# A layer with dilated attention and gMLP on 8 cores: v is turned one item later in each head, and v of the first head third moves behind k1

## The chip, the cores and the metric

The kernel runs on 8 cores of one Trainium2 chip, all with one program and with tokens of their own; cores 0 to 3 lie on one die, 4 to 7 on the other. No data passes between cores. The metric is the device time of the slowest core in microseconds: before the change 696.42 us, median of 3 runs (695.81 to 697.76). Less is better.

## The reference

One decoder layer is computed for a prompt of 512 tokens and for 8 samples of 8 tokens with 512 cached positions each, width 2048, in float32:

```python
q, k, v, z_b, u, v_a, z_a, g_a, g_b = project_in(x, w_in, b_in)   # x @ w_in + b_in, split by columns
q = rope(q, pos); k = rope(k, pos)
for g, (win, dil) in enumerate(((128, 1), (512, 4), (2048, 16))):  # 8 heads of 128 in each group
    outs.append(dilated_attn(q[:, :, g], k[:, :, g], v[:, :, g], win, dil))   # softmax and values
o_b = merge_dilation_groups(outs)            # weights: softmax over the groups' log-sum-exp
y_a = gelu(u) * (tril(w_s) @ layer_norm(gelu(v_a)) + b_s) * silu(z_a)         # gMLP, chunks of 128
y_b = o_b * silu(z_b)
merged = sigmoid(g_a) * (y_a @ w_o_a) + sigmoid(g_b) * (y_b @ w_o_b)
x = layer_norm(alpha * x + merged @ w_out)
```

Outputs are x of both token groups, the new rotated keys and the values, and the normalised v rows of the gMLP of the samples.

## The kernel before, in words

**Items.** All weights come as 168 items of 1 MB (`w_items`), each in two halves of 512 KB, in the order of the list `ITEMS` (line 99). An item of the input projection is one block of 128 output columns: `k(g)`, `v(g)`, `q(g)` of dilation group g for one head, or a block of zb, va, u, za. An item is wide where many tokens are needed (392 columns of tokens for k and v of group 0, 264 for va; `WIDE`, line 117) and short otherwise (136 or 72 columns). Gates, branches and output are items of another form (512 columns of weights at a time).

**Heads.** The first 144 items are 8 frames of 18 items, one for each head (`frame_items`, line 88): first the nine items of q, k and v, then nine items of other work (`REST_OF_FRAME`). In frame 0 the items 9 to 12 are zb, 13 is va; in frame 2 item 9 is va, 10 to 12 are u and 13 is va. Positions in the frame say after which item the attention steps of the head stand (line 199): scores after item 8, exponentials with item 9 (10 in head 0), the scaling by the sums with item 10 (11 in head 0), the turn of v after item 11, the turn of the weights p after 13, the weighing of the values after 15. Masking of the scores stands at the scores' position on VectorE, one item later in head 0 (`head_at`, line 210).

**One item's way.** SyncE loads a half into a ring of 4 items (`ring`, line 438). ScalarE rounds it to fp32r (`wh`, line 794), VectorE subtracts to get the rest in bf16 (`wl`, line 421, the split), both three items ahead of TensorE (`LEAD`). TensorE multiplies the high part of the weights with the high and low parts of x (lines 593, 595) and the low part with bf16 x (598) into one of three banks (`acc`). ScalarE puts the sum with its bias in place (814, 817); for short items VectorE adds the other half (971). GpSimd rotates k and q. `wh` and `wl` have room for six halves.

**The turn of v.** v comes out with its columns on partitions, and the weighing needs its tokens there. `turn_task` (TensorE) transposes vT in six pieces at line 665 into two banks of `score`: pieces 0 to 3 into bank 4, pieces 4 and 5 into bank 3. ScalarE copies them to vK (853, 856, 857). Bank 4 also takes the turned va block of the gMLP (681), which stands after the item behind each va item and is read by ScalarE at 869 and 870. Bank 3 also holds a quarter of the scores, so the second part of the turn waits until the scores have been masked (semaphore `masked`, VectorE line 993).

**What sets the order.** Nothing is scheduled by a compiler: each engine's program is a loop over items, written in its own block, and the tables decide where a step stands in every engine's loop. ScalarE reads the turn after the roundings of the same item number. SyncE stores k and v of a head (464, 467) at the turn's position plus 7, ahead of that item's weights, since its loop runs 7 items ahead.

Of the kernel before, what the change touches and what calls it, by code (L numbers as in the profile page):

```python
# [87 lines left out]
def frame_items(f):  # L88
    q, k, v = (lambda g: ("q", g, f, Q_BLOCK + 8 * g + f)), (lambda g: ("k", g, f, K_BLOCK + 8 * g + f)), (
        lambda g: ("v", g, f, V_BLOCK + 8 * g + f))  # L90
    rest = REST_OF_FRAME[f]

    first = [k(0), v(0), k(1), q(1), k(2)] if f == 0 else [k(0), k(1), q(1), k(2), v(0)]
    return first + [q(2), q(0), v(1), v(2)] + rest

ITEMS = [i for f in range(HEADS) for i in frame_items(f)]
FRAME = len(ITEMS) // HEADS  # L100
B0 = len(ITEMS)
# [94 lines left out]

POS_SCORE, POS_EXP, POS_NORM, POS_PTURN, POS_VTURN, POS_PV = 8, 9, 10, 13, 11, 15

AT_STATS = (item_no("va", 0, 3) + 2, FRAME * (LAST_VA + 1) - 1)
AT_SQRT = AT_STATS[1]
# [1069 lines left out]
```

How the kernel before makes its waits and increments, by code:

```python
        def wait_frame(engine, f, kinds):  # L393
            mine = [n for n in range(FRAME * f, FRAME * (f + 1)) if ITEMS[n][0] in kinds]
            for bank in sorted({SUM_AT[n][0] for n in mine}):
                engine.wait_ge(*put_of(max(n for n in mine if SUM_AT[n][0] == bank)))
# [4 lines left out]
        def wait_short(engine, parts):  # L402
            for by_vector in (False, True):
                if count := sum((part in SHORT_BY_VECTOR) == by_vector for part in range(parts)):
                    engine.wait_ge(x_short[by_vector], count)
# [23 lines left out]
        @block.sync  # L430
# [1 line left out]
            def weights(n):  # L432
                for half in range(2):
                    if (old := ring_before(n)) is not None:
                        sp.wait_ge(*split_of(old, half))
                    elif n >= RING:
                        sp.wait_ge(pv_done, HEADS)
                    sp.dma_start(raw(n, half), w_items[n, half]).then_inc(w_loaded[RING_AT[n][0]][half], 16)
                    if n == 0:
                        for part in X_AFTER[half]:
                            load_x(part)
# [7 lines left out]
            for n in range(RING, N_ALL):  # L449
                f, p = divmod(n, FRAME)
                if p == RING + LEAD + 3 and f < HEADS:
                    if f > 0:
                        sp.wait_ge(pv_done, f)
                    else:
                        sp.wait_ge(x_split, X_PARTS)
# [11 lines left out]
                weights(n)  # L468
            sp.wait_ge(acc_done, item_no("v", 0, HEADS - 1) + 1)
            sp.dma_start(lng[0:ROWS], ln_g).then_inc(ln_in, 16)
```

## Time and profile before

| | |
|---|---|
| three runs | 695.81, 696.42, 697.76 us |
| profiled execution, its own time | 692.91 us |
| its span (slowest core, 6) | 691.1 us |
| spans of the 8 cores | 682.2 to 691.1 us |
| TensorE busy | 656.9 us, 95% of the span |
| VectorE / ScalarE / GpSimd busy | 505.3 / 460.4 / 174.4 us |
| DMA | 195.97 MB, mean 284 GB/s |

The times in the rows below are microseconds from the span's start; "x8" is a group of eight like instructions in a row. What stands in brackets at the end of a timeline row is the idle time of that engine just before, and what ended it.
### The profile page before, as it was taken

The page shows a single profiled execution, that of the slowest core. Times are in us where ns is not written, and L with a number is a line of the kernel's source. Part 1 is how long each engine was busy: PE and PEld are TensorE (multiplying, and loading weights), DVE is VectorE, ACT ScalarE, POOL GpSimd, SP SyncE. Part 2 cuts the span into 40 slices and gives each one's busy share as a digit, 9 for nine tenths or more (in the row PEclk, how much of TensorE's full clock was granted, in tenths as well). Part 3 has the DMA queues.
Part 4 walks back from the last instruction along what each step waited for, and adds up shares of the span by engine and source line. Part 5 has one row for each costly group of instructions (what it writes and reads, how often), then busy time and mean ns, then how long its engine had stood idle before and what let it go on. Part 6 is the DMA issues. An engine that isn't in the chain of part 4 may idle for free.

```text
span 691.1 us, 12542 instructions; the slowest of 8 cores (682.2 to 691.1 us)
## 1 busy us (share of the span) xinstructions
PE 656.9 (95%) x5024; PEld 537.1 (78%) x5024; DVE 505.3 (73%) x581; ACT 460.4 (67%) x584; POOL 174.4 (25%) x151
## 2 busy tenths in 40 slices
PE   4997999999999899999999999999999999999992
PEld 2796999899998899978887689768976896655441
DVE  4797556795567558998568847975788578899877
ACT  6775865688455756577547845784579557886762
POOL 0371016610352004710442026202520253000000
PEclk9999799999999799999999999999999999999998
DMA  8999999989699876999989999998899989999993
GB/s 256 334 332 328 293 252 298 321 265 303 184 265 307 220 220 175 295 310 309 310 268 272 243 331 288 334 296 293 259 326 266 315 264 316 332 332 331 331 292 80
DMA packets 62770, 195.97 MB, mean 284 GB/s; under 512 B 13101, under 2 KB 15405, under 8 KB 62568
## 3 DMA queue, kind: packets, MB, share of 16 engines
q1 hardware_dynamic: 61416, 190.54, 88.5%
q0 software_dynamic: 1296, 4.63, 2.6%
q8 instruction: 40, 0.66, 0.4%
q14 instruction: 18, 0.15, 0.1%
HBM read 192.75 MB, written 2.39 MB: 282 GB/s over the span
## 4 chain that ended last, share of the span: by engine, by line
PE 68%; DMA 14%; DVE 8%; POOL 3%; ACT 3%; issue 2%; SPq 1%; DVEq 0%; ACTq 0%
PE acc L593 22%; PE acc L598 13%; PE acc L595 8%; DMA ring_late<-in_w_items 7%; DMA ring<-in_w_items 6%; DVE wl L421 6%; PE acc L629 5%; PE acc L630 5%; PE acc L631 5%; PE score L737 4%; ACT wh L794 3%; POOL rot L513 1%; POOL rot L514 1%; POOL qT L516 1%; PE score L673 1%
## 5 line engine op out<-in xcount | busy, mean ns | idle before, releaser
L421 DVE TENSOR_TENSOR wl<-ring,wh 128x1024 bf16<-128x1024 f32 x320 | 406.7, 1302 | 146.4 <-ACT wh L794 145.3
L794 ACT ACTIVATE wh<-ring 128x1024 fp32r<-128x1024 f32 x320 | 326.2, 1050 | 98.3 <-PE acc L598 44.8
L593 PE MATMUL acc<-xhl,wh 128*128 128x144 f32 (+3 forms) x1664 | 320.2, 305 | 12.7 <-DVE wl L421 11.7
L593 PEld LDWEIGHTS acc<-xhl,wh 128*128 128x128 f32 x1664 | 241.2, 195 | 20.2 <-DVE wl L421 10.9
L598 PE MATMUL acc<-xb,wl 128*128 128x72 bf16 (+3 forms) x1664 | 151.2, 236 | 0.0
L595 PE MATMUL acc<-xhl,wh 128*128 128x392 f32 (+1 forms) x384 | 123.6, 332 | 0.0
L598 PEld LDWEIGHTS acc<-xb,wl 128*128 128x128 bf16 x1664 | 94.9, 100 | 25.4 <-issue 6.6
L513 POOL TENSOR_TENSOR rot<-kT,sin 64x392 f32<-64x392 f32 (+1 forms) x16 | 18.1, 1129 | 240.7 <-ACT kT L814 195.9
L595 PEld LDWEIGHTS acc<-xhl,wh 128*128 128x128 f32 x384 | 75.8, 197 | 0.4 <-issue 0.2
L629 PE MATMUL acc<-wh,xhl 128*72 128x512 f32 x128 | 74.1, 579 | 0.0
L630 PE MATMUL acc<-wh,xhl 128*72 128x512 f32 x128 | 50.3, 393 | 0.0
L631 PE MATMUL acc<-wl,xb 128*72 128x512 bf16 x128 | 48.4, 378 | 0.0
L629 PE MATMUL score<-wh,xhl 128*72 128x512 f32 x64 | 34.4, 538 | 3.6 <-DVE wl L421 3.4
L513 POOL TENSOR_TENSOR rot<-qT,sin 64x72 f32<-64x72 f32 (+1 forms) x16 | 18.7, 1168 | 53.0 <-DVE qT L971 52.8
L629 PEld LDWEIGHTS acc<-wh,xhl 128*72 128x72 f32 x128 | 18.3, 143 | 14.8 <-issue 1.4
L514 POOL TENSOR_TENSOR rot<-kT,sin 64x392 f32<-64x392 f32 (+1 forms) x16 | 28.3, 1771 | 1.3
L630 PEld LDWEIGHTS acc<-wh,xhl 128*72 128x72 f32 x128 | 18.3, 143 | 9.6 <-issue 1.4
L630 PE MATMUL score<-wh,xhl 128*72 128x512 f32 x64 | 25.2, 393 | 0.0
L631 PE MATMUL acc<-wl,y 128*72 128x512 bf16 x64 | 24.2, 379 | 0.0
L631 PE MATMUL score<-wl,xb 128*72 128x512 bf16 x64 | 24.2, 378 | 0.0
L631 PEld LDWEIGHTS acc<-wl,xb 128*72 128x72 bf16 x128 | 14.2, 111 | 11.6
L794 ACT ACTIVATE wh<-ring_late 128x1024 fp32r<-128x1024 f32 x16 | 16.9, 1059 | 8.5 <-DMA ring_late<-in_w_items 8.4
(142 smaller groups left out, 625.6 us busy)
## 6 DMA issues: line engine op xcount, KB each, us to landing
ring<-in_w_items SPq DMA_DIRECT2D x320, 512.0 KB, 7.7
ring_late<-in_w_items SPq DMA_DIRECT2D x16, 512.0 KB, 16.3
cK<-in_cache_k SPq DMA_DIRECT2D x8, 448.0 KB, 7.3
cV<-in_cache_v SPq DMA_DIRECT2D x8, 448.0 KB, 8.6
xw<-in_x_t SPq DMA_DIRECT2D x8, 424.0 KB, 10.9
gates<-in_bias_gates POOLq DMA_DIRECT2D x2, 576.0 KB, 9.7
out_k<-kT SPq DMA_DIRECT2D x24, 36.0 KB, 5.8
out_v<-vT SPq DMA_DIRECT2D x24, 36.0 KB, 5.0
```

Of the source, the lines that this page charges most:

```text
L421: return nc.vector.tensor_tensor(out, src, hi.bitcast(F32), ALU.subtract)
L513: part_turned(g_.tensor_tensor(turned[top], own[bottom], table(sin, bottom), ALU.mult))
L514: part_turned(g_.tensor_tensor(turned[bottom], own[top], table(sin, top), ALU.mult))
L516: g_.tensor_tensor(own, own, turned, ALU.add).then_inc(roped, 1)
L593: mm(out, wh[:, slot, kk], upper(k), start=k == 0, stop=False)
L595: mm(out, wh[:, slot, kk], low(k), start=False, stop=False)
L598: last = mm(out[:, 0:x1.shape[-1]], wl[:, slot, kk], x1, start=False, stop=half == 1 and kk == HK - 1)
L629: mm(out, high_low(t, 0), upper, start=first and t == 0, stop=False)
L630: mm(out, high_low(t, 1), upper, start=False, stop=False)
L631: end = mm(out, short(t), rest, start=False, stop=last and t == QUAD - 1)
L737: last = mm(score[:, 0, 0:ROWS], value, pT[0:keys, t], start=t == 0, stop=t == tiles - 1)
L794: go(wh[:, s % HALVES], raw(n, half), ACT.Copy).then_inc(w_round, 1)
```

## The change

Two edits. In frame 0 the first items are k0, k1, v0 in place of k0, v0, k1, the order that the other frames have for k0 and k1. And the position of v's turn is 12 instead of 11, in all heads; it moves the transposes on TensorE, the copies of ScalarE and, since it hangs on the same number, the stores of k and v on SyncE by one item.

```diff
@@ frame_items @@
-    first = [k(0), v(0), k(1), q(1), k(2)] if f == 0 else [k(0), k(1), q(1), k(2), v(0)]
+    first = [k(0), k(1), v(0), q(1), k(2)] if f == 0 else [k(0), k(1), q(1), k(2), v(0)]
     return first + [q(2), q(0), v(1), v(2)] + rest
...
-POS_SCORE, POS_EXP, POS_NORM, POS_PTURN, POS_VTURN, POS_PV = 8, 9, 10, 13, 11, 15
+POS_SCORE, POS_EXP, POS_NORM, POS_PTURN, POS_VTURN, POS_PV = 8, 9, 10, 13, 12, 15
```

TensorE's program around the turn of head 0 before the change, from items 10 and 11 (four groups of x8 each) to the start of item 13 (264 columns):

```order
L593 MATMUL acc<-xhl,wh 128x144 x8
L598 MATMUL acc<-xb,wl 128x72 x8
L665 MATMUL score<-ident,vT 128x128 x5
L665 MATMUL score<-ident,vT 24x128
L593 MATMUL acc<-xhl,wh 128x144 x8
L598 MATMUL acc<-xb,wl 128x72 x8
L593 MATMUL acc<-xhl,wh 128x144 x8
L598 MATMUL acc<-xb,wl 128x72 x8
L593 MATMUL acc<-xhl,wh 128x264
```

And after it, the same stretch:

```order
L593 MATMUL acc<-xhl,wh 128x144 x8
L598 MATMUL acc<-xb,wl 128x72 x8
L593 MATMUL acc<-xhl,wh 128x144 x8
L598 MATMUL acc<-xb,wl 128x72 x8
L593 MATMUL acc<-xhl,wh 128x144 x8
L598 MATMUL acc<-xb,wl 128x72 x8
L665 MATMUL score<-ident,vT 128x128 x5
L665 MATMUL score<-ident,vT 24x128
L593 MATMUL acc<-xhl,wh 128x264
```

The six transposes stand behind the two halves of item 12, directly ahead of the wide item 13; in head 2 the rows are the same, with the turned va block (L681) ahead of item 11.

ScalarE's program in head 2, before the change, from the read of the turned va block (L869, L870) through items 11 and 12:

```order
L869 ACTIVATE vN<-score 128x2x128
L870 ACTIVATE vN<-score 8x128
L886 ACTIVATE sc<-sc,small 72x1560
L817 ACTIVATE ya<-acc,bias 128x72
L794 ACTIVATE wh<-ring 128x1024 x2
L853 ACTIVATE vK<-score 128x512
L856 ACTIVATE vK<-score 128x128
L857 ACTIVATE vK<-score 24x128
L817 ACTIVATE ya<-acc,bias 128x72
L794 ACTIVATE wh<-ring 128x1024 x3
```

And after it:

```order
L869 ACTIVATE vN<-score 128x2x128
L870 ACTIVATE vN<-score 8x128
L886 ACTIVATE sc<-sc,small 72x1560
L817 ACTIVATE ya<-acc,bias 128x72
L794 ACTIVATE wh<-ring 128x1024 x2
L817 ACTIVATE ya<-acc,bias 128x72
L794 ACTIVATE wh<-ring 128x1024 x2
L853 ACTIVATE vK<-score 128x512
L856 ACTIVATE vK<-score 128x128
L857 ACTIVATE vK<-score 24x128
L794 ACTIVATE wh<-ring 128x1024
```

The three copies of v stand behind the put (L817) and the two roundings (L794) of one item more; the read of the turned va block keeps its place.

## Rows read from the trace of the kernel before

**Rows 1.** Cores: span of each core and mean granted clock.
```profile
core 2: 684.9 us, clock 0.989
core 6: 691.1 us, clock 0.981
```
**Rows 2.** The page: busy time of TensorE, its clock in 40 slices, DMA in all.
```profile
PE 656.9 (95%) x5024; PEld 537.1 (78%) x5024; DVE 505.3 (73%) x581; ACT 460.4 (67%) x584; POOL 174.4 (25%) x151
PEclk9999799999999799999999999999999999999998
DMA packets 62770, 195.97 MB, mean 284 GB/s; under 512 B 13101, under 2 KB 15405, under 8 KB 62568
```
**Rows 3.** Waits of TensorE: waited for, us in total, times, longest.
```profile
PE score L665 <- DVE tops L993: 3.3, 1, 3.3
PE score L665 <- ACT vN L870: 2.1, 1, 2.1
```
**Rows 4.** Timeline of TensorE, head 0: start, us, instruction, idle before it.
```profile
59.97 1.12 PE L593 MATMUL acc<-xhl,wh 128*128 128x144 f32 x8 [1.10 <-DVE wl L421]
...
64.39 0.63 PE L665 MATMUL score<-ident,vT 128*128 128x128 f32 x4
68.30 0.66 PE L665 MATMUL score<-ident,vT 128*128 128x128 f32 x2 [3.28 <-DVE tops L993]
...
73.16 0.57 PE L593 MATMUL acc<-xhl,wh 128*128 128x264 f32 x1
...
77.90 0.37 PE L593 MATMUL acc<-xhl,wh 128*128 128x264 f32 x1
...
80.85 0.98 PE L673 MATMUL score<-ident,sc 72*128 72x72 f32 x13
```
**Rows 5.** Timeline of VectorE, head 0: last split of item 12, splits of item 13.
```profile
65.00 1.23 DVE L421 TENSOR_TENSOR wl<-ring,wh 128x1024 bf16<-128x1024 f32 x1 [0.19 <-ACT wh L794]
...
68.40 2.35 DVE L421 TENSOR_TENSOR wl<-ring,wh 128x1024 bf16<-128x1024 f32 x2
```
**Rows 6.** Timeline of TensorE and ScalarE, head 2, item 11 and the turn.
```profile
223.24 1.09 PE L593 MATMUL acc<-xhl,wh 128*128 128x144 f32 x8
...
225.39 0.43 PE L598 MATMUL acc<-xb,wl 128*128 128x72 bf16 x8
...
227.54 0.25 ACT L870 ACTIVATE vN<-score 8x128 f32<-8x128 f32 x1
...
227.93 1.51 PE L665 MATMUL score<-ident,vT 128*128 128x128 f32 x6 [2.11 <-ACT vN L870]
```
**Rows 7.** Windows of core 6, then core 2: stretch, busy us, clock, DMA share, GB/s.
```profile
228.00:232.00 4.00, 4.00 (x25) 3.92 (x26) 2.59 (x4) 4.00 (x7) 0.00 (x0) 0.50 0.77 218
...
228.00:232.00 4.00, 4.00 (x48) 3.98 (x47) 2.59 (x4) 4.00 (x9) 0.00 (x0) 1.00 0.87 234
```
**Rows 8.** Timeline: start of the scores of heads 2 and 3, core 6, then core 2.
```profile
212.22 0.88 PE L720 MATMUL score<-kT,qT 128*72 128x392 f32 x2 [0.20 <-POOL qT L516]
...
295.58 0.88 PE L720 MATMUL score<-kT,qT 128*72 128x392 f32 x2 [0.20 <-POOL qT L516]
...
211.82 0.88 PE L720 MATMUL score<-kT,qT 128*72 128x392 f32 x2 [0.20 <-POOL qT L516]
...
290.64 0.88 PE L720 MATMUL score<-kT,qT 128*72 128x392 f32 x2 [0.20 <-POOL qT L516]
```
**Rows 9.** Timeline, first third: v0 starts, split of item 2, k1, q1 start.
```profile
24.25 0.48 PE L593 MATMUL acc<-xhl,wh 128*128 128x392 f32 x1
...
27.04 1.23 DVE L421 TENSOR_TENSOR wl<-ring,wh 128x1024 bf16<-128x1024 f32 x1 [1.79 <-ACT wh L794]
...
32.66 1.31 PE L593 MATMUL acc<-xhl,wh 128*128 128x272 f32 x8
...
35.81 1.10 PE L593 MATMUL acc<-xhl,wh 128*128 128x144 f32 x8
```
**Rows 10.** Windows of core 6 near the end, columns as in rows 7.
```profile
575.00:660.00 85.00, 83.63 (x401) 49.89 (x402) 73.09 (x82) 65.41 (x75) 0.98 (x1) 1.00 1.00 327
```

## The prediction

> **What bounds the kernel now.** I read the cores first: eight cores end between 682.2 and 691.1 us, and the slowest, core 6, sets the time [rows 1]. Then the busy times: TensorE is busy for 95% of the span, and its granted clock falls below full speed in two places, slices 5 and 14 of 40 (69 to 86 us and 225 to 242 us) [rows 2]. So TensorE bounds the kernel, and time can be won only where it idles or runs at the low clock. Third, the list of waits by engine: after the start and the supply of weights, the two longest waits of TensorE stand at line 665, which is the turn of v, one for VectorE and one for ScalarE [rows 3]. Fourth, the timeline around each of them.
>
> In head 0 TensorE ends item 11 and the first four transposes and then idles 3.28 us until the scores have been masked; item 12 comes behind that, item 13 at 73.16 [rows 4]. The low clock reigns there: item 13's first half takes 4.74 us (73.16 to 77.90) and its second 2.95 (77.90 to 80.85) [rows 4]. In head 2 the turn of v wants the bank from which ScalarE is still reading the turned va block: item 11 began at 223.24 and was over by 225.8, ScalarE's read ends at 227.8, and the turn starts at 227.93 after 2.11 us of idling [rows 6]. Core 6 then has a granted clock of 0.50, while core 2 with the same wait stays at 1.00 [rows 7]. From the scores of head 2 to those of head 3 core 6 takes 295.58 - 212.22 = 83.36 us, core 2 290.64 - 211.82 = 78.82 [rows 8]: one low stretch costs 4.54 us. Behind that place the two are alike: core 6 has 691.1 - 295.58 = 395.5 us to go, core 2 684.9 - 290.64 = 394.3 [rows 1, 8]. So what is won before 295 us should arrive at the end nearly whole.
>
> **The first third of head 0.** k1 moves ahead of v0; no instruction is added. k1 takes 35.81 - 32.66 = 3.15 us and can start when k0 ends, at 24.25 [rows 9]. v0 then could start at 27.40, but its weights, item 2 in the stream, are split only at 27.04 + 1.23 = 28.27 [rows 9]: a new wait of 0.87 us, and items 3 to 9 run 0.87 us later. The cover is the supply further on: item 10 idles 1.10 us at 59.97 for weights that arrive when they arrive [rows 4]. The delay is smaller than that, so it is swallowed there; were the cover gone it would cost 0.9. A gain is bounded too: k1's weights leave the buffers sooner, which can bring forward weights that TensorE waits for at 59.97 by at most the 1.10 us waited. Bounds -1.1 and +0.9, taken 0, nearest to the row in which the wait is the longer.
>
> **The turn in head 0.** Six transposes move behind item 12, and three copies of ScalarE behind the rounding of item 15. Item 12 may start at 64.39, when item 11 has ended; its second half's split ends at 65.00 + 1.23 = 66.23, and half a short item is 1.2 us (item 11 of head 2 took 2.6 us from 223.24 to the end of its last piece, which overlaps the next item by about 0.2), so it ends near 67.5 [rows 4 to 6]. The turn then waits only for the masked scores, 68.3 as now. But VectorE, which is not helped, splits item 13 only after masking: 68.40 plus half of 2.35, that is 69.6 [rows 5]. So item 13 starts at 69.6 instead of 73.16, 3.56 us earlier: that wait is late next. If the low clock again lasts until 77.9, the 8.3 us from 69.6 hold 1.75 halves of 4.74, the rest takes 0.25 x 2.95 = 0.74, and the item ends at 78.6 instead of 80.85: **2.2 us** gained. If the clock stays high, it ends at 69.6 + 5.9 = 75.5, and 5.3 are gained. If the clock falls before the turn, through the supply waits alone, item 12 is slow as today and only the part of 3.28 us that item 12 doesn't fill goes: I bound it at 0.7 below. I take 2.2: the two supply waits, part of the mask wait and now one for item 13 remain, 3 to 3.5 us in all by the times above, against about 5 now.
>
> **The turn in head 2.** Item 12 fills the wait: it would run from 225.7 to 228.1, and the bank is free at 227.8 [rows 6]. Margin 0.3 us. **2.1 us** go on every core. With no idling left there, the low stretch should go too: **4.5 us** on the cores that have it, core 6 among them. Bounds for the two together: 0 (the wait comes back elsewhere) to 6.7.
> The low clock costs by rule what it lasts times one half (the Trainium skill, TensorE: Matmul & The Clock Gate, Terms). From 228 to about 237.5 that is 4.75 us against the 4.54 of the two cores' difference, so the trace agrees within 0.2; by the rule the sum below would be 0.2 larger.
>
> **The turn in the other heads.** No wait at line 665 is listed there, so nothing is won, and I see nothing lost: item 12 of the later heads is longer, and the reading of v by ScalarE is used only at the weighing of values three items on. Head 1 keeps its item order. Behind ScalarE's copies stand the put and rounding for item 13 and 16; item 13 is wide in heads 0 to 2 (5.9 us), which covers 1.1 us of copies. The six stores of k and v go one item later on the DMA queue, behind the weights of the next head's first item; those are the weights of a wide item and six items ahead, so neither is late. Taken 0.
>
> **Sum**, for core 6: 691.1 - 2.2 - 2.1 - 4.5 = 682.3 us of span. Core 2, today 684.9, loses 4.3 and ends near 680.6, so core 6's value stands. Core 6's execution lasted 692.9 with what lies around the span, and becomes 684.1. The three runs have a median of 696.42, 3.5 above the profiled one; taking off the same 8.8 gives **687.6 us**.
>
> **Rivals.**
> A. *The low clock stays away in both places, on all cores.* For it: the longest idling, 3.28 us, shrinks to about 1. Against it: eight cores must all keep the clock, and head 0 still has four short waits. 5.3 instead of 2.2: 3.1 more, 684.5 us.
> B. *Only idling goes, the low stretch of head 2 stays on some core.* For it: its cause is inferred, and two cores with the same wait differ. Against it: nothing idles there any more, and every low stretch in rows 2 stands at an idling. 2.2 + 2.1 = 4.3: 692.1 us.
> C. *No change.* From 575 to 660 us the DMA is busy at 1.00 of its share, moving 327 GB/s [rows 10]. If that stream of weights already ran at its end date, an earlier TensorE would only wait longer. For it: TensorE idles 1.4 of these 85 us, for weights. Against it: cores 2 and 6 arrive 5 us apart and need the same time to the end. 696.4 us.
> D. *Slower: shared supply.* If all cores come to the end together, the memory they share could give each less. In the 85 us of rows 10 a core moves 27.8 MB; at 284 GB/s, the mean of the whole span [rows 2], this takes 98 us, 13 more against 8.8 won: 700.6 us. It decides once the rate drops below 290, where 10.9 us are lost (8.8 and the 2.1 below). For it: the supply is the closest second limit. Against it: cores differ by only 5 us today.
> E. *The change does not do what it says*: the turn finds its bank no freer, since ScalarE's read slips by more than the 0.3 us margin. The read at 227.5 does not depend on item 12, so a wait of tenths at most; it is inside my own range.
> The Trainium skill says that the clock's ramp varies from run to run of one kernel (same page, What's actually happening); that two cores with one wait part ways in rows 7 agrees. By it A and the forecast trade places from run to run.
>
> **How the numbers follow.** Forecast 0.58, A 0.17, B 0.13, C 0.07, D 0.05. The forecast's own range is 685 to 690. For 8 in 10 I go down to 683 to take in A and up to 692.5 to take in B; C and D stay outside. Within 0.3% of before (2.1 us, about what a measurement of this kernel can tell) lie C and hardly anything else. Faster 0.88, same 0.07, slower 0.05.
>
> **What would show it.** Right: no wait at line 665 above 1 us on any core; item 13 of head 0 starting near 69.6 behind the split; granted clock 1.00 from 220 to 240 us on all cores; 76.7 us between the scores of heads 2 and 3 on every core; cores within about 4 us at the end. The first third is right if v0 starts about 0.9 us behind k1 and the scores of head 0 start within a microsecond of now. Wrong if the clock falls in head 2 all the same (B), if the waits for weights after 640 us grow by what was won (C), or if a new low stretch opens where none is now.

## The result and the profile after

The changed kernel takes 691.63 us (median of 21 runs) where the kernel before takes 698.51 in the same session (21 runs): ratio 0.990, 95% interval 0.9873 to 0.9928, so 5 to 9 us faster, 6.9 by the medians; 8.8 were forecast. In two later sessions the same pair gave 0.9867 (0.9845 to 0.9890) and 0.9866 (0.9846 to 0.9886), 9 us. In some executions of either kernel the cores of one die run much slower; the ratios leave those executions out.

In the profile, the cores of the changed kernel, beside [rows 1]:

```profile
core 0: 688.5 us, clock 0.962
...
core 2: 689.5 us, clock 0.959
...
core 6: 682.9 us, clock 0.979
```

Core 6 has come down from 691.1 to 682.9 us; core 2, 684.9 before, now sets the time with 689.5. The page's rows that answer to [rows 2], of core 2:

```profile
PE 663.9 (96%) x5024; PEld 543.3 (79%) x5024; DVE 504.4 (73%) x581; ACT 458.6 (67%) x584; POOL 172.8 (25%) x151
PEclk9989999999998999999998999998999899989888
```

The two 7s in the clock, the half-speed stretches at slices 5 and 14, are gone. In their place stand many 8s, of which the profile before has only the last; they are taken up below. The waits of TensorE at line 665 [rows 3] have shrunk to one of 0.2 us on this core, and none is longer on any other; the timeline of core 6 shows the place in head 0, in the columns of [rows 4, 5]:

```profile
65.84 1.12 PE L593 MATMUL acc<-xhl,wh 128*128 128x144 f32 x8
67.07 0.63 PE L665 MATMUL score<-ident,vT 128*128 128x128 f32 x4
67.87 0.41 PE L665 MATMUL score<-ident,vT 128*128 128x128 f32 x2 [0.17 <-DVE tops L993]
67.97 2.35 DVE L421 TENSOR_TENSOR wl<-ring,wh 128x1024 bf16<-128x1024 f32 x2
69.32 0.36 PE L593 MATMUL acc<-xhl,wh 128*128 128x264 f32 x1 [1.04 <-DVE wl L421]
...
75.14 0.98 PE L673 MATMUL score<-ident,sc 72*128 72x72 f32 x13
```

Item 12 now fills the time in which the scores are masked, and the wait of 3.28 us has become one of 0.17. The next wait is the one that was forecast: item 13 waits 1.04 us for its split, which VectorE begins only after masking, and starts at 69.32 (forecast 69.6). The granted clock stays up, so item 13 ends at 75.14 instead of 80.85. Head 2 on the same core, beside [rows 6] and [rows 8]:

```profile
207.25 0.88 PE L720 MATMUL score<-kT,qT 128*72 128x392 f32 x2 [0.20 <-POOL qT L516]
...
223.05 0.25 ACT L870 ACTIVATE vN<-score 8x128 f32<-8x128 f32 x1
223.97 0.85 PE L665 MATMUL score<-ident,vT 128*128 128x128 f32 x6
...
284.67 0.88 PE L720 MATMUL score<-kT,qT 128*72 128x392 f32 x2 [0.20 <-POOL qT L516]
```

The turn starts with no wait, 0.7 us after ScalarE's read of the bank (the rows at 207.25 and 284.67 are the scores of heads 2 and 3). From scores to scores it is 77.42 us instead of 83.36.

What took part of the gain back is in the windows of core 2 of the changed kernel, of which this is one, columns as in [rows 7]:

```profile
216.00:220.00 4.00, 4.00 (x42) 3.77 (x41) 1.65 (x2) 2.40 (x3) 0.00 (x0) 0.81 0.80 292
```

The granted clock is 0.81 here, with TensorE fully busy and waiting for nothing. Core 2 has nine such stretches of some 15 us each, which begin at 37, 213, 365, 466, 537, 561, 611, 635 and 658 us; the profile before has none on any core. Core 2 starts the scores of head 3 at 287.00:

```profile
287.00 0.88 PE L720 MATMUL score<-kT,qT 128*72 128x392 f32 x2 [0.20 <-POOL qT L516]
```

From there it needs 689.5 - 287.0 = 402.5 us against 394.3 before [rows 1, 8]. From the scores of head 3 to those of head 7 the eight cores take 282.7 to 288.0 us here, against 279.4 to 279.5 in the profile before.

Of the signs that the prediction named for being right, three are missed in this profile: the clock is not at 1.00 from 220 to 240 us on all cores (an 0.81 stretch of core 2 reaches into it), the scores of heads 2 and 3 lie 76.6 to 78.7 us apart and not 76.7 on every core, and the cores end 6.6 us apart, not 4. A fourth is missed on core 6: its scores of head 0 start at 56.28 us for 54.89 before, behind an 0.81 stretch; in the later sessions they start at 54.7 to 57.2 us with the changed kernel and at 54.9 to 59.4 with the kernel before. The sign of being wrong "if a new low stretch opens where none is now" is there.

### The profile page after: what moved, and what is told of

Same layout as the page of the kernel before. It is cut to its first block, busy times and chain, and to the rows that moved or that the text cites. A ratio compares the mean times of both kernels' runs of the same rounds, so it can differ in the third digit from the quotient of the medians.

```text
span 689.5 us, 12542 instructions; the slowest of 8 cores (682.9 to 689.5 us)
## 1 busy us (share of the span) xinstructions
PE 663.9 (96%) x5024; PEld 543.3 (79%) x5024; DVE 504.4 (73%) x581; ACT 458.6 (67%) x584; POOL 172.8 (25%) x151
## 4 chain that ended last, share of the span: by engine, by line
PE 82%; DVE 6%; DMA 4%; POOL 3%; ACT 2%; SPq 1%; issue 1%; DVEq 0%; ACTq 0%
PE acc L593 25%; PE acc L598 14%; PE acc L595 9%; PE acc L629 7%; PE acc L630 7%; PE acc L631 6%; DMA ring<-in_w_items 4%; DVE wl L421 4%; PE score L737 4%; PE score L629 2%; PE score L630 2%; PE score L631 2%; ACT wh L794 2%; PE score L704 1%; PE score L673 1%
## 5 line engine op out<-in xcount | busy, mean ns | idle before, releaser
L794 ACT ACTIVATE wh<-ring 128x1024 fp32r<-128x1024 f32 x320 | 325.2, 1050 | 87.5 <-PE acc L598 39.2
L598 PE MATMUL acc<-xb,wl 128*128 128x72 bf16 (+3 forms) x1664 | 153.2, 238 | 0.0
L595 PE MATMUL acc<-xhl,wh 128*128 128x392 f32 (+1 forms) x384 | 121.7, 328 | 0.0
L629 PE MATMUL acc<-wh,xhl 128*72 128x512 f32 x128 | 75.6, 591 | 0.0
L630 PE MATMUL acc<-wh,xhl 128*72 128x512 f32 x128 | 51.0, 399 | 0.0
L629 PE MATMUL score<-wh,xhl 128*72 128x512 f32 x64 | 39.1, 611 | 0.2 <-DVE wl L421 0.2
L630 PE MATMUL score<-wh,xhl 128*72 128x512 f32 x64 | 26.4, 413 | 0.0
L631 PE MATMUL score<-wl,xb 128*72 128x512 bf16 x64 | 25.9, 405 | 0.0
L631 PE MATMUL acc<-wl,y 128*72 128x512 bf16 x64 | 25.6, 400 | 0.0
L516 POOL TENSOR_TENSOR kT<-kT,rot 128x392 f32<-128x392 f32 (+1 forms) x16 | 21.5, 1342 | 1.3
```

Of the source, the lines that this page charges most:

```text
L516: g_.tensor_tensor(own, own, turned, ALU.add).then_inc(roped, 1)
L595: mm(out, wh[:, slot, kk], low(k), start=False, stop=False)
L598: last = mm(out[:, 0:x1.shape[-1]], wl[:, slot, kk], x1, start=False, stop=half == 1 and kk == HK - 1)
L629: mm(out, high_low(t, 0), upper, start=first and t == 0, stop=False)
L630: mm(out, high_low(t, 1), upper, start=False, stop=False)
L631: end = mm(out, short(t), rest, start=False, stop=last and t == QUAD - 1)
```

## Experiments

All twelve ran on one chip, in three sessions after the result's. For the result no chip is on record. Where an expectation below speaks of another chip, only another session is on record. A ratio is always to the kernel before in the same session.

**Do the 0.81 stretches belong to the change?** The kernel before, twice more; no edit.

> The kernel before, unchanged, once more. The profile after the change shows long stretches at a granted clock of 0.81 on all cores, 4 to 14 us each, that the profile before did not show. Theory 1: they belong to the chip and the run, and the kernel before has them too: then this run shows several stretches at 0.81 as well, and a ratio of 1.00. Theory 2: the change brings them, since the cores, without their stalls, now work densely at the same time: then no 0.81 here, only the half-speed stretches near 68 and 228 us.

> The kernel before once more, beside the changed one on one chip, for its granted clock. If the stretches at 0.81 belong to the chip, this run and the changed kernel's run both have them or both lack them. If the changed kernel brings them, only its run has them.

The first gave 1.0002 (0.9988 to 1.0017). The second is a single execution, 691.01 us. Neither profile has a stretch at 0.81; both have the half-speed stretches. From the page of the first:

```profile
PEclk9997799999999799999999999999999999999998
```

And from its windows, of core 5:

```profile
228.00:232.00 4.00, 4.00 (x31) 4.00 (x31) 2.55 (x3) 2.29 (x7) 0.00 (x0) 0.50 0.88 244
```

That alone doesn't decide; the changed kernel beside them does.

> The changed kernel, unchanged. Theory (0.81 belongs to the chip): on a chip without these stretches it does like the turn alone, which gave 0.989: ratio 0.988 to 0.991, spans near 680 to 684 us. Rival (the first third costs or brings 0.81 stretches when it goes with the turn): 0.81 stretches here again and a ratio of 0.992 or more.

0.9867 (0.9845 to 0.9890), spans 677.4 to 682.4 us, and no 0.81 anywhere:

```profile
PEclk9998899999999999999999999999999999999997
```

The two 8s are no 0.81: they are one half-speed stretch of this core, 0, from 62.3 to 72.5 us, which lies partly in each of the two slices. So the change does not bring the stretches by itself: in none of the twelve profiles taken here, of either kernel or a variant, is there one. They go with the chip, or its state, in the session of the result. Theory 1 holds that far, but not as it was put: the kernel before did not have them here either. Whether the changed kernel meets more of them than the kernel before, when they do occur, is open. The one profile of it that could belong to that session is an execution of 692.91 us, below all 21 of its times there (693.77 and more), and it has none. The medians there are higher for both: 698.5 and 691.6 us, against 692.4 to 693.9 and 683.2 to 684.1 here.

**The parts of the change, each alone.** The turn in all heads without the first third:

```diff
-POS_SCORE, POS_EXP, POS_NORM, POS_PTURN, POS_VTURN, POS_PV = 8, 9, 10, 13, 11, 15
+POS_SCORE, POS_EXP, POS_NORM, POS_PTURN, POS_VTURN, POS_PV = 8, 9, 10, 13, 12, 15
```

> Only the turn one item later in all heads; the first third as before. Theory: the turn carries the whole gain, ratio 0.99 (0.985 to 0.995), both half-speed stretches gone or nearly, item 13 of head 0 starting near 69.5 us. Rival: the first third carries part of it, since it takes supply waits away near 60 us: then a half-speed stretch near 64 to 78 us remains on some cores and the ratio is 0.993 to 0.997.

0.9891 (0.9874 to 0.9909): the whole gain, within the intervals. Of the theory one part missed: the half-speed stretch of head 2 is gone on all cores, that of head 0 is still there on five of eight, as the rival had it, yet without the rival's loss of time. The first third without the turn:

```diff
-    first = [k(0), v(0), k(1), q(1), k(2)] if f == 0 else [k(0), k(1), q(1), k(2), v(0)]
+    first = [k(0), k(1), v(0), q(1), k(2)] if f == 0 else [k(0), k(1), q(1), k(2), v(0)]
```

> Only k1 ahead of v0 in head 0; the turn as before. Theory: no effect on the time, ratio 0.998 to 1.002; v0 starts 0.9 us behind k1, TensorE waits less at item 10, the wait for the masked scores stays at 2.5 to 3.5 us and the half-speed stretch behind it too. Rival: it shortens the waits ahead of the turn, so that the clock falls on fewer cores or later: ratio 0.993 to 0.997.

1.0002 (0.9990 to 1.0013): nothing, as forecast. The new wait for item 2 is 0.2 to 0.7 us long on three cores and 0.15 or less on the others, and the turn's wait for the masked scores stays at 2.9 to 3.8 us on six of eight. All cores have the half-speed stretch of head 0.

The turn in one head only, first head 2 and then head 0 (with `f == 0` in the same line):

```diff
-    late = 1 if f == 0 and pos in (POS_SCORE, POS_EXP, POS_NORM) else 0
+    late = 1 if (f == 0 and pos in (POS_SCORE, POS_EXP, POS_NORM)) or (f == 2 and pos in (POS_VTURN, POS_VTURN + RING + LEAD)) else 0
```

> The turn one item later in head 2 alone; the rest as before. Theory: the 2.1 us wait and the half-speed stretch near 228 us go (76.7 us between the scores of heads 2 and 3), head 0 keeps its wait and its stretch: 6.6 us less on the slowest core, ratio 0.990 to 0.993. Rival (the stretch hits only some cores and others are then slowest, so only the wait counts): 2.1 us, ratio 0.997.

0.9925 (0.9908 to 0.9943), 5.2 us. From scores to scores head 2 takes 76.5 to 76.6 us on all eight cores, 78.8 to 83.6 before. The rival, that only the wait counts, would have been 0.997 and falls.

> The turn one item later in head 0 alone. Theory: head 2 keeps its 2.1 us wait and its half-speed stretch on some cores; head 0 gives 2 to 3 us on the slowest core: ratio 0.996 to 0.998, and with the 0.9925 of head 2 alone the two make the 0.989 of the whole. Rival: what is won in head 0 is lost again in waits before head 1's scores: ratio 0.999 to 1.001.

0.9928 (0.9906 to 0.9951), 5.0 us, twice what was expected. Two cores' rows from the timelines around the scores of head 1 say why; first the kernel before (its first repetition, core 0), then this one (core 3, its latest):

```profile
136.31 0.88 PE L720 MATMUL score<-kT,qT 128*72 128x392 f32 x2 [0.20 <-POOL qT L516]
```

```profile
132.29 0.88 PE L720 MATMUL score<-kT,qT 128*72 128x392 f32 x2 [0.20 <-POOL qT L516]
```

The latest core starts the scores of head 1 at 132.29 instead of 136.31, 4.0 us earlier (in the two other profiles of the kernel before the latest is at 135.80 and 136.08). Five of the eight cores still have a half-speed stretch between 56 and 76 us, where all eight had one before; but it is shorter, 6.8 us in the mean against 9.4 in the first profile. The 2.1 us wait of head 2 and its half-speed stretch (here on five cores) remain, as they should. But part of the gain comes up there, which neither expectation had: the two cores that are latest at the scores of head 1 (3 and 6) keep their clock in head 2, and the stretch of the others is mostly 6.8 us long, where it was 10.2 on nine of the eleven cores that had it in the three profiles before. So at the scores of head 3 the latest core is at 291.28, against 295.66 to 296.87. One profile does not tell whether that is more than chance. It does show that the two parts (5.2 and 5.0 us alone, 9.2 together) need not add up, since each is a difference of the latest of eight cores.

**Is the first third worth something beside the turn?** Both kernels in one session:

> The turn alone once more, beside the whole change on one chip. Alone on another chip each gave 0.9891 (0.9874 to 0.9909) and 0.9867 (0.9845 to 0.9890). Theory: the first third adds nothing, both within 0.001 of each other. Rival: with the turn moved, the first third is worth 1 to 2 us, since fewer waits for weights near 60 us let the clock fall on fewer cores: this kernel 0.0015 to 0.003 above the next.

> The changed kernel once more. Theory: as the turn alone, 0.986 to 0.990. Rival: 0.0015 to 0.003 below it, with the half-speed stretch of head 0 on fewer cores (4 of 8 in the last run against 5 of 8 with the turn alone).

0.9877 (0.9857 to 0.9898) and 0.9866 (0.9846 to 0.9886); medians 683.50 and 683.17 us. The half-speed stretch of head 0 was on five and six of eight cores with the turn alone, on three and three with the whole change (the "4 of 8" in the second expectation should read three; in the profile of the result it was on none). This speaks for the rival's mechanism, but its worth in time, if any, is under what these intervals can tell.

**Two attempts at the stretch that is left.** v0 of head 0 in fifth place, as in all other heads:

```diff
-    first = [k(0), k(1), v(0), q(1), k(2)] if f == 0 else [k(0), k(1), q(1), k(2), v(0)]
+    first = [k(0), k(1), q(1), k(2), v(0)]
```

> The changed kernel, with v0 of head 0 in fifth place, as in the other heads, so behind q1 and k2. Theory (the weights arrive at the DMA's rate, and short items run faster than that): TensorE waits for weights early, near 27 to 35 us, in several waits of 1 to 2 us, and less at 60; the waits' sum is the same, so the ratio is 0.986 to 0.992 unless the clock falls early. Rival: each early wait is made up later for nothing and the clock of head 0 stays up on all cores: ratio under 0.985.

0.9864 (0.9843 to 0.9885), median 682.79 us. No core has a half-speed stretch at 56 to 76 us; five have a short one between 30 and 39. So the rival was right on the clock of head 0 and wrong on the time, which lies in the theory's range. The scores of head 1 start at 129.2 to 131.1 us, against 129.3 to 133.2 with the changed kernel, but the time is the same within the intervals. In its profile the latest core is 2.1 us ahead at the scores of head 7 (564.4 for 566.5 with the changed kernel) and loses that again in the last stage, of which more below. It is a match for the changed kernel, not a proven improvement.

The wide va item at the head of the other work of frame 0, on top of the turn alone:

```diff
-    ZB[0:4] + VA[0:1] + U[0:2] + VA[1:2] + U[2:3],
+    VA[0:1] + ZB[0:4] + U[0:2] + VA[1:2] + U[2:3],
```

> The turn one item later in all heads, and in frame 0 the wide va item moved from item 13 to item 9, ahead of the four short zb items, so that TensorE works 5.9 us while weights arrive. Theory: the half-speed stretch that is left near 60 to 74 us comes from the waits for weights behind the run of short items; with them gone no core has it, and the slowest core ends 2 to 4 us earlier than with the turn alone: ratio 0.983 to 0.987. Rival: the weights run at the DMA's rate, so TensorE waits as long in the short items that now come later, and the masked scores, now item 13's neighbours, still hold: ratio 0.988 to 0.991, as the turn alone.

0.9978 (0.9960 to 0.9997), a loss of most of the gain, and outside both expected ranges. TensorE's waits for weights around 60 us did go. But ScalarE's put of va, behind a rounding that waits for its DMA, and with a table load of its own, came late, and the turn of va waited for it. Timeline and a window of core 6:

```profile
62.60 1.06 ACT L794 ACTIVATE wh<-ring 128x1024 fp32r<-128x1024 f32 x1 [0.25 <-DMA ring<-in_w_items]
63.68 1.28 ACT L814 ACT_TABLE_LOAD   x1
64.97 0.48 ACT L814 ACTIVATE vaT<-acc,bias 128x264 f32<-128x264 f32 x1
65.60 0.85 PE L681 MATMUL score<-ident,vaT 128*128 128x128 f32 x3 [2.00 <-ACT vaT L814]
```

```profile
92.00:96.00 4.00, 4.00 (x19) 3.74 (x19) 2.59 (x3) 1.99 (x3) 0.00 (x0) 0.50 0.76 257
```

A wait of 2.00 us, and on this core the clock stayed at half speed from 65.6 us to 99.8, with TensorE busy behind the wait; its scores of head 1 started at 143.71. On five cores it came back at 76 to 79 us. On core 3 it fell only behind a second wait, at 74 us, and came back at 94; on core 4, with a wait of 2.24 us at the same place, it never fell.

The same again on the changed kernel, with the first va turned two items behind and v of head 0 turned after item 13 (the move of `VA[0:1]` is in it as above and not shown again, and TensorE's wait for the put of va names the va item instead of the item just before):

```diff
-    if _n > 0 and ITEMS[_n - 1][0] == "va":
-        TURNS += [(_n, "va", ITEMS[_n - 1][2])]
+    for _j in range(8):
+        if _n == item_no("va", 0, _j) + (2 if _j == 0 else 1):
+            TURNS += [(_n, "va", _j)]
...
-    late = 1 if f == 0 and pos in (POS_SCORE, POS_EXP, POS_NORM) else 0
+    late = 1 if f == 0 and pos in (POS_SCORE, POS_EXP, POS_NORM, POS_VTURN, POS_VTURN + RING + LEAD) else 0
```

> The changed kernel, with the first va item at item 9 of frame 0, its turn two items behind it instead of one (after item 11), and the turn of v of head 0 after item 13. The va item alone at that place brought a wait of 1.6 to 2.1 us for ScalarE's put of it, and a half-speed stretch behind. Theory: with the turns at these distances neither turn waits, and neither do the short items; no half-speed stretch in head 0 on any core, scores of head 1 near 128 to 130 us on all cores, ratio 0.983 to 0.986. Rival: the wait goes to the items behind (their splits come at the DMA's rate): ratio 0.987 to 0.991.

0.9935 (0.9908 to 0.9962), worse than the changed kernel, and by its middle above the ranges of theory and rival alike. The rival's mechanism holds, its size does not: the wait went to the items behind. In core 1's timeline (line numbers are one higher in this kernel):

```profile
71.18 1.47 PE L594 MATMUL acc<-xhl,wh 128*128 128x144 f32 x8 [2.09 <-DVE wl L422]
```

and core 1 runs at half speed from 72 to 96 us. A single wait of 2 us again goes with a half-speed stretch; in head 0 seven of the eight cores have one here.

## Why the prediction was right, and where its sizes were off

- *The sum.* 8.8 us forecast; 6.9 measured in the result's session, and 9.2 and 9.3 later (the ratios 0.9867 and 0.9866 of 693 us). The sum is right in size, but two of its terms are not: head 0 was put too low and head 2 too high, so that the sum came out near is in part luck. The time itself, 691.6, lies outside the forecast's own range of 685 to 690 and inside the wide one up to 692.5; 2.1 us of the 4.0 above 687.6 are the kernel before, which took 698.5 in the session of the result and not 696.4.
- *First third, 0.* Right: 1.0002 alone. The new wait of v0 was 0.87 forecast; in the changed kernel's profile it is 0.5 to 1.0 on three cores and absent on the others, where k0 ended later: core 6 starts v0 at 28.23, when its weights are split.
- *Head 0, 2.2 us.* The instructions fell as worked out (item 13 at 69.32 for 69.6, its wait 1.04 for 1.0, VectorE next). The term is mis-sized: 5.0 us alone (3.4 to 6.5). The step that failed is "if the low clock again lasts until 77.9". I took the stretch as a fixed one that stays; in fact it was on no core in the result's profile, which is rival A's mechanism (75.14 for its 75.5) without its time of 684.5, since the 0.81 stretches came in, and on three of eight in each of two later sessions, where it ended at 71.5 to 74.7 us. And I sized the term on core 6, although the maximum over eight cores is what counts: with the turn of head 0 alone the latest core came down by 3.5 to 4.0 us there, and by 4.4 to 5.6 at the scores of head 3.
- *Head 2, 2.1 + 4.5 us.* The mechanism is right in both halves. The wait is gone on all cores (76.5 to 76.6 us between the scores in the later sessions, 76.7 forecast), and no half-speed stretch stands there in any of the profiles with the turn of head 2 moved, against three to five cores in each of those without. Rivals B and E fall. The prediction's check of what a low stretch costs came out better than it is: on core 6 the granted clock stood at 0.50 from 227.5 to 237.8 us, 10.2 us, half of which is 5.1 against the 4.54. The term was too large in its end effect: 5.2 us alone (4.0 to 6.4) for 6.6. At the scores of head 3 the latest core was indeed 6.2 to 7.4 us earlier (289.5 against 295.7, 296.9 and 296.5 in the three profiles of the kernel before), but behind the scores of head 7 the cores took up to 118.1 us, against at most 116.7 in those three. So the step that failed is that what is won before 295 us arrives nearly whole: one to two microseconds were left in the last stage.
- *Other heads, 0.* Right where the clock is full: from the scores of head 3 to those of head 7 it is 279.38 us on core 6 before (574.96 - 295.58), 279.3 to 279.6 on all cores in the three profiles of the kernel before, and 279.4 to 279.5 in both repetitions of the changed kernel. Rivals C and D fall with the time.
- *The last stage.* From the scores of head 7 to the end one core takes 112 to 119 us, and what differs is TensorE's waits at line 629 for split weights, here of the longest and the shortest, cores 1 and 2 with v0 in fifth place (119.1 and 112.1 us), in the columns of [rows 3]:

```profile
PE score L629 <- DVE wl L421: 5.0, 9, 1.9
...
PE score L629 <- DVE wl L421: 1.2, 2, 0.8
```

The mean over the cores was 114.6, 114.3 and 113.6 us before, and in the profiles of the later sessions with the turn of head 2 moved between 113.8 and 116.1; the two repetitions of the changed kernel, which come there at 563.9 and 564.5 us in the mean, took 116.0 and 113.8. So an execution can lose more there than the parts of the change differ by. No run separates shared supply, rival D, from chance, so why the waits differ stays open.

- *What the forecast did not have:* the 0.81 stretches. Core 2, on which they are 15 us long, takes 8.2 us longer behind 287 us than before, and sets the time. A half-speed stretch in rival A's sense was thought of, a third value of the clock was not.

## What to carry to other kernels

A wait of 2 to 3 us on TensorE costs more than its length when the granted clock falls behind it: here the wait of 2.1 us cost up to 6.9 us between the scores of heads 2 and 3 where it fell (83.5 against 76.6) and 2.2 where it did not (78.8). So move a consumer one item behind its producer's release before shortening anything, and look first whether the item put in between has its own inputs ready. And size such a term on all cores, since the maximum over the cores, not the traced one, is the time.

## What the runs showed of the hardware

- After one wait of about 2 us the granted clock fell to 0.50 on some cores and not on others: with the turn of head 2 unmoved, on three to five of eight cores in five profiles (and with va first not on core 4, behind a wait of 2.24 us). It came back after 7 to 10 us on all of them but one (3.4 us), but on core 6 of the kernel with va first it stayed at half speed for 34 us, with TensorE fully busy behind the wait (0.50 at 92 to 96 us), longer than I had taken any such stretch to last.
- In the result's profile the granted clock stood at 0.81 for stretches of 15 us on cores 0 to 3 and of 4 to 10 us on cores 4 to 7, which is neither of the two levels of 1.2 and 2.4 GHz. Cores 0 and 1 had them at the same times, so had cores 2 and 3, while the two pairs differed: five of the stretches began together within 2 us on all four cores, the others on one pair alone. The Trainium skill (TensorE: Matmul & The Clock Gate, Seeing it yourself) tells of a peak-current limit that takes a die to 13/16 of the clock once three of its cores run dense matmuls. The value agrees; that the whole die is taken at once does not, since at 216 us of its own span core 2 is at 0.81 and core 0 at 1.00, and at 292 us core 0 is at 0.81 and core 2 at 1.00. In the later sessions the same kernel had none.
